# Slot table and one-hot rows of a mixture-of-experts stage in bf16 parts instead of f32

### Which function is being tuned?

```python
logits = (hf @ router_w + router_b).astype(jnp.float32)
top_vals, top_idx = lax.top_k(logits, TOP_K)
gates = jax.nn.softmax(top_vals, axis=-1)
...
dest = pad_start[e_sorted] + jnp.arange(A) - grp_start[e_sorted]
row_token = jnp.full((P,), N, dtype=jnp.int32).at[dest].set(tok_sorted.astype(jnp.int32))
...
xs = x_pad[row_token].reshape(n_blk, EXPERT_BLOCK, D)

def expert_block(args):
    xb, e = args
    return _clamped_swiglu(xb, w1[e], b1[e], w2[e], b2[e])

ys = lax.map(expert_block, (xs, block_expert)).reshape(P, D)
y_assign = ys[dest] * g_sorted[:, None].astype(ys.dtype)
out = jax.ops.segment_sum(y_assign, tok_sorted, num_segments=N)
```

### What was edited?

The table holds eight bf16 columns per entry in place of four f32 ones. The three values are first made in f32 in a staging area, and then each is cut into bf16 parts: row and token in two, the gate in three, and the eighth column is zero. The one-hot rows are written as bf16. TensorE multiplies bf16 by bf16, eight columns for each token tile. After it, VectorE adds the columns in pairs (a reduction over two), waits for that, and then makes the three values from the sums.

```diff
--- before.py
+++ after.py
@@ -211,7 +211,9 @@
         bend = view(51, NE)
         bstart = routing[:, 864:896]
         slot_no = arena[:, 63 * 256 + 128:64 * 256]
-        vtab = view(55, NT * NE * 4).rearrange("p (t e c) -> p t e c", t=NT, c=4)
+        vtab = view(55, NT * NE * 4).bitcast(BF16).rearrange("p (t e c) -> p t e c", t=NT, c=8)
+        hot_b = view(52, NT * P // 2).bitcast(BF16).rearrange("p (t s) -> p t s", t=NT)
+        stage = routing[:, 256:640].rearrange("p (c t e) -> p c t e", c=3, t=NT)
         egf = sb("egf", [P, MAXBLK])
         egi = sb("egi", [P, MAXBLK], U32)
         bendi = sb("bendi", [P, NE + 2], U32)
@@ -1005,7 +1007,7 @@
 
             every = [P, NE, TOPK]
             asg = cst[:, C_ASG:C_ASG + NT * TOPK].rearrange("p (t k) -> p t k", t=NT)
-            tab_r, tab_g = vtab[:, :, :, 0], vtab[:, :, :, 2]
+            tab_r, tab_g = stage[:, 0, :, :], stage[:, 2, :, :]
 
             def route(t):
 
@@ -1024,11 +1026,11 @@
                 link(V.tensor_reduce(tab_r[:, t, :], tmp4[:, t, :, :], AX.X, ALU.add))
                 dve.wait_ge(s["v_memb"], t + 1)
                 V.scalar_tensor_tensor(tab_r[:, t, :], memb[:, t, :], -float(EMPTY), tab_r[:, t, :], ALU.mult, ALU.add)
-                link(V.tensor_scalar(vtab[:, t, :, 1], memb[:, t, :], cst[:, C_TOK + t:C_TOK + t + 1], None, ALU.mult))
+                link(V.tensor_scalar(stage[:, 1, t, :], memb[:, t, :], cst[:, C_TOK + t:C_TOK + t + 1], None, ALU.mult))
 
             for t in range(NT):
                 if t == NT - 1:
-                    V.memset(vtab[:, :, :, 3], 0.0)
+                    V.memset(vtab[:, :, :, 7], 0.0)
                     link(V.tensor_copy(slot_no, cst[:, C_SLOT:C_SLOT + P]))
                     dve.wait_ge(s["c_mod12"], 3)
                     route(0)
@@ -1085,6 +1087,15 @@
             link(V.tensor_tensor(gk, gk, gsum[:, :, None].to_broadcast([P, NT, TOPK]), ALU.mult))
             link(V.tensor_tensor(eq4[:], eq4[:], gk[:, :, None, :].to_broadcast([P, NT, NE, TOPK]), ALU.mult))
             link(V.tensor_reduce(tab_g, eq4[:], AX.X, ALU.add))
+
+            for c in range(2):
+                V.tensor_copy(vtab[:, :, :, 2 * c], stage[:, c, :, :])
+            link(V.tensor_copy(vtab[:, :, :, 4], tab_g))
+            for c in range(2):
+                V.tensor_tensor(vtab[:, :, :, 2 * c + 1], stage[:, c, :, :], vtab[:, :, :, 2 * c], ALU.subtract)
+            link(V.tensor_tensor(tab_g, tab_g, vtab[:, :, :, 4], ALU.subtract))
+            link(V.tensor_copy(vtab[:, :, :, 5], tab_g))
+            link(V.tensor_tensor(vtab[:, :, :, 6], tab_g, vtab[:, :, :, 5], ALU.subtract))
             dve.wait_ge(s["v_tables"], 1)
 
             last_b = dve.value_load(bendi[0:1, NE:NE + 1], min_val=0, max_val=MAXBLK - 2)
@@ -1093,7 +1104,7 @@
 
                 e = dve.value_load(egi[0:1, bass.ds(g, 1)], min_val=0, max_val=NE - 1)
                 dve.wait_ge(b_tab, g)
-                V.tensor_tensor(hot, slot_no[:, None, :].to_broadcast([P, NT, P]),
+                V.tensor_tensor(hot_b, slot_no[:, None, :].to_broadcast([P, NT, P]),
                                 pos[:, :, bass.ds(e, 1)].to_broadcast([P, NT, P]), ALU.is_equal).then_inc(b_hot, 1)
                 dve.wait_ge(b_hot, g + 1)
                 V.tensor_scalar(slot_no, slot_no, float(P), None, ALU.add).then_inc(b_chain, 1)
@@ -1101,9 +1112,11 @@
 
             def table(g):
                 dve.wait_ge(b_tab, g + 1)
-                V.tensor_scalar(idx_out[:, bass.ds(g, 1)], ps[:, 6, 0:1], float(EMPTY), None, ALU.add)
-                V.tensor_scalar(cur_tok[:], ps[:, 6, 1:2], float(EMPTY), None, ALU.add)
-                V.tensor_copy(gcol[:, bass.ds(g, 1)], ps[:, 6, 2:3]).then_inc(b_idx, 1)
+                V.tensor_reduce(st[:, 152:156], ps[:, 6, 0:8].rearrange("p (c j) -> p c j", j=2), AX.X, ALU.add).then_inc(b_sum, 1)
+                dve.wait_ge(b_sum, g + 1)
+                V.tensor_scalar(idx_out[:, bass.ds(g, 1)], st[:, 152:153], float(EMPTY), None, ALU.add)
+                V.tensor_scalar(cur_tok[:], st[:, 153:154], float(EMPTY), None, ALU.add)
+                V.tensor_tensor(gcol[:, bass.ds(g, 1)], st[:, 154:155], st[:, 155:156], ALU.add).then_inc(b_idx, 1)
 
             def select(dst, g, signal):
                 V.tensor_tensor(dst[0:96, :], cst[0:96, C_PM:C_PM + 1].to_broadcast([96, P]),
@@ -1529,7 +1542,7 @@
                 if not first:
                     pe.wait_ge(b_xL, g)
                 for t in range(NT):
-                    last = T.matmul(ps[:, 6, 0:4], hot[:, t, :], vtab[:, t, bass.ds(e, 1), :].rearrange("p e c -> p (e c)"),
+                    last = T.matmul(ps[:, 6, 0:8], hot_b[:, t, :], vtab[:, t, bass.ds(e, 1), 0:8].rearrange("p e c -> p (e c)"),
                                     start=(t == 0), stop=(t == NT - 1))
                 last.then_inc(b_tab, 1)
 
```

More of the change, by code:

```diff
@@ L259, in build @@
         (b_hot, b_tab, b_idx, b_gat, b_xps, b_xH, b_xL, b_sig, b_hread, b_act, b_aps, b_aH, b_aL, b_yev, b_sca,
-         b_selA, b_selB, b_chain, b_cur, b_one, b_issued) = (sem("b_" + n) for n in (
+         b_selA, b_selB, b_sum, b_chain, b_cur, b_one, b_issued) = (sem("b_" + n) for n in (
              "hot", "tab", "idx", "gat", "xps", "xH", "xL", "sig", "hread", "act", "aps", "aH", "aL", "yev",
-             "sca", "selA", "selB", "chain", "cur", "one", "issued"))
+             "sca", "selA", "selB", "sum", "chain", "cur", "one", "issued"))
         f_ld, f_pair, f_sum, f_sq, f_sd, f_o, f_zero, f_hot, f_turn, f_hotT, f_y, f_last, f_clear, f_base = (sem("f_" + n) for n in (
```

### What did one profiled run look like?

One profiled execution on the slowest core, in us unless ns is written; L12 is line 12 of the kernel. 1 busy time (PEld: TensorE's weight loads), 2 busy tenths in 40 slices (PEclk: granted clock), 3 DMA queues, 4 the chain that ended last, 5 costly groups with the idle time before them and its releaser, 6 DMA issues.

```text
span 1630.8 us, 22664 instructions
## 1 busy us (share of the span) xinstructions
PE 1543.1 (95%) x6975; PEld 1220.7 (75%) x6976; DVE 1400.9 (86%) x1175; ACT 1030.6 (63%) x834; POOL 175.2 (11%) x133
## 2 busy tenths in 40 slices
PE   1899998589999999999999999999999999999997
PEld 1555577568888888888888888888888888888874
DVE  4398766669999999999999999999999999999987
ACT  1113744247777777777777777777777777777762
POOL 1001642000000000000100000000100000000110
PEclk9798979679999999999999999999999999999999
DMA  9933430767888883788888888789888884888855
GB/s 338 412 122 113 171 107 40 297 216 300 360 361 361 363 361 144 314 362 355 358 358 356 359 360 357 325 345 372 361 361 372 364 368 176 324 332 355 359 218 245
DMA packets 80051, 494.23 MB, mean 303 GB/s; under 512 B 13714, under 2 KB 14454, under 8 KB 26172
## 3 DMA queue, kind: packets, MB, share of 16 engines
q1 hardware_dynamic: 48908, 331.15, 49.7%
q10 hardware_dynamic: 19008, 138.42, 21.2%
q0 software_dynamic: 12112, 24.37, 4.3%
HBM read 489.15 MB, written 25.44 MB: 316 GB/s over the span
## 4 chain that ended last, share of the span: by engine, by line
PE 86%; DVE 7%; DMA 4%; issue 1%; SPq 1%; ACT 1%; DVEq 0%; ACTq 0%; POOLq 0%
PE ps L1566 31%; PE ps L1595 23%; PE ps L1569 15%; DMA w_slots<-in_w_mod 3%; DVE arena L864 2%; PE ps L1560 2%; PE ps L1549 2%; PE ps L1542 2%; PE ps L1427 2%; PE ps L1305 2%; PE ps L1532 2%; PE ps L1308 1%; PE ps L1585 1%; DVE arena L823 1%; PE ps L1341 1%
## 5 line engine op out<-in xcount | busy, mean ns | idle before, releaser
L715 ACT ACTIVATE w_ring<-w_slots 128x2048 fp32r<-128x2048 f32 x272 | 521.7, 1919 | 257.9 <-PE ps L1569 172.5
L1115 DVE TENSOR_TENSOR w_ring<-w_slots,w_ring 128x2048 fp32r<-128x2048 f32 x272 | 616.7, 2287 | 75.6 <-ACT w_ring L715 71.7
L1566 PE MATMUL ps<-w_ring,xT 128*128 128x512 f32 x2176 | 556.7, 398 | 0.0
L1566 PEld LDWEIGHTS ps<-w_ring,xT 128*128 128x128 f32 x2176 | 406.4, 189 | 86.0 <-issue 0.6
L1595 PE MATMUL ps<-w_ring,aT 128*128 128x512 f32 x1632 | 384.6, 395 | 0.0
L1595 PEld LDWEIGHTS ps<-w_ring,aT 128*128 128x128 f32 x1632 | 308.0, 189 | 67.3 <-issue 0.3
L1121 DVE TENSOR_TENSOR w_ring<-w_slots,w_ring 128x2048 fp32r<-128x2048 f32 x136 | 308.2, 2286 | 25.6 <-ACT w_ring L719 25.6
L719 ACT ACTIVATE w_ring<-w_slots 128x2048 fp32r<-128x2048 f32 x136 | 261.1, 1922 | 63.5 <-PE ps L1569 53.6
L1569 PE MATMUL ps<-w_ring,xT 128*128 128x512 f32 x1088 | 292.9, 391 | 0.0
L1569 PEld LDWEIGHTS ps<-w_ring,xT 128*128 128x128 f32 x1088 | 205.3, 189 | 44.3
L486 POOL DMA_INDIRECT ys_scratch<-arena,cur_out x33 | 63.9, 1938 | 904.5 <-ACT arena L710 904.5
(11 more groups left out here) (259 smaller groups left out, 1236.8 us busy)
## 6 DMA issues: line engine op xcount, KB each, us to landing
w_slots<-in_exp_w SPq DMA_DIRECT2D x260, 1024.0 KB, 10.0
w_slots<-in_exp_w ACTq DMA_DIRECT2D x132, 1024.0 KB, 7.4
w_slots<-in_w_mod SPq DMA_DIRECT2D x16, 1024.0 KB, 18.6
w_slots<-in_w_in SPq DMA_DIRECT2D x8, 1024.0 KB, 21.0
w_slots<-in_w_mod SPq DMA_DIRECT2D x16, 512.0 KB, 5.3
w_slots<-ys_scratch SPq DMA_DIRECT2D x4, 2048.0 KB, 11.0
w_slots<-in_w_out SPq DMA_DIRECT2D x4, 1024.0 KB, 4.8
arena<-in_x SPq DMA_DIRECT2D x1, 2048.0 KB, 14.6
```

What stands on the lines that cost most here:

```text
L715: nc.scalar.activation(w_ring[:, (k + off) % NRING, HI, :], w1_slots[:, k, :], ACT.Copy).then_inc(h_w1, 1)
L1115: V.tensor_tensor(w_ring[:, r, LO, :], w1_slots[:, k, :], w_ring[:, r, HI, :].bitcast(F32), ALU.subtract).then_inc(d_w1, 1)
L1566: T.matmul(ps[:, n, :], xT[:, x, k, :], w_ring[:, r, HI, 512 * n:512 * n + 512], start=False, stop=False)
```

### What were the times without the change?

| | us |
|---|---|
| median of 3 runs | 1630.12 (1626.22 to 1632.92) |
| the profiled execution's own time | 1632.63 |
| its span in the trace | 1630.8 |
| PE (matmul) busy | 1543.1 (95%) |
| DVE (VectorE) busy | 1400.9 (86%) |
| ACT (ScalarE) busy | 1030.6 (63%) |
| share of PE in the chain that ended last | 86% |

### Did it help?

Change in run time: -1.4%.

The changed kernel takes 1607.35 us (median of 4 runs, 1605.81 to 1608.91), against 1631.52 us for the kernel before (4 runs, 1626.22 to 1633.02): a ratio of 0.9858 with a 95% interval of 0.9831 to 0.9884, so 24 us or 1.4% faster (by the interval, 19 to 28 us).

What follows compares the result with a forecast made beforehand. The prediction took TensorE to set the pace: 0.59 us less for each of 34 tables, 20 us in all, against 2 us once for splitting the table, so 1630 - 20 + 2 = 1612 us, range 1605 to 1622 us.

Steps and rivals of the forecast that it cites:

- TensorE sets the pace there: Steady middle blocks: TensorE's work follows without a gap around the table, so one table costs TensorE 1.01 us.
- Four bf16 loads cost 0.42 us: Table product on TensorE: four bf16 passes replace eight, sized at 0.42 us, removing 0.59 us from each of 34 tables.
- The cut costs 1.5 to 2 us once: Ahead of the first one-hot: splitting the table takes eight small operations of 0.15 to 0.25 us, 1.5 to 2 us once.
- The added sum falls into VectorE's idle time: VectorE after the table: sum of pairs with its wait, some 0.25 us, fits in 1.05 us idle before the next low part.
- The one-hot comparison with a bf16 output is unchanged: One-hot rows for the table: writing the comparison's output as bf16 was taken to leave its cost unchanged.
- Faster transfers follow: Weight transfers in this stage: they should keep up with the shorter time, since no engine waited for one; no size given.

### Why was the prediction right, and which terms were off?

**The outcome and its cause.** The change was forecast to save 18 us and saved 24 (1631.5 to 1607.4 us, ratio 0.9858, interval 0.9831 to 0.9884). The main cause is TensorE's time for one slot table, which stands in an otherwise unbroken stream of products (counted from the end of the load before it to the start of the load behind it): it fell from 1.04 to 0.35 us, and the block from 36.83 to 36.12 us. Over 34 blocks that is 24.1 us. When the table stayed at four bytes but went through in one pass instead of two (as fp32r, a four-byte type), the block was 36.38 us and the kernel 14 us faster than before. So of the 0.71 us per block the halved passes give 0.45, and bf16 brings the other 0.26.

**"TensorE sets the pace there": right.** The forecast read this from loads that followed each other without a gap over a table. In the trace after, the whole block moved up by what the table gave up, and with each table computed twice it grew by just the 0.10 us of the added passes.

**"Four bf16 loads cost 0.42 us": the wrong size for a right step.** The forecast took 0.105 us per load from the bf16 loads of the bias product, two of which cover 0.21 us. They belong to products of 512 columns, and start 0.11 us apart (0.21 us less the 0.10 us that one lasts); the table's loads, for products of eight columns, start 0.025 us apart. One load lasts about as long in both, 99 and 96 ns. That the number of columns makes the difference is the likely reason; no run varied it alone. With twice as many passes the kernel took 1610.61 us, 3.3 us more; 0.025 us 4 x 34 times is 3.4 us. What the forecast did not have is 0.26 us of idle time ahead of the first bf16 load behind the fp32r products. The trace before has the same 0.26 us ahead of the bf16 bias loads of each block's first product (line 1560, at 807.26 us), so it could be read there beforehand. The two together, the idle time and the four passes, are 0.35 us, counted from the end of the load before; that it is near 0.42 is luck. The stretch before, counted so, is 1.04 us and not 1.01. So each block gave 0.69 to 0.71 us and not 0.59: 24 us and not 20.

The Trainium skill, "TensorE: Matmul & The Clock Gate", section "Weight-path perf modes — Fast Weight Load (FWL) and DoubleRow", says that weight loads run fast where there are 128 weights and the type is not FP32, about twice as fast as measured on trn2. The traces agree in size: 96 ns for one bf16 load, 192 ns for f32 and 191 ns for fp32r. No run here shows which path the loads took. The same page, section "Wait — 56ns, not 53.3ns?", states that small matmuls never start closer than about 25 ns; the pass added in the run with the doubled table cost 0.025 us, which agrees.

**"The cut costs 1.5 to 2 us once": right in kind, half the size.** Eight operations of 128 elements per partition were priced at 0.15 to 0.25 us each, which makes 1.2 to 2 us, and took 3.7 us together, 0.45 to 0.73 us for those that stand alone in the trace. The first table came 3.8 us later. With the cut alone added to the kernel before, the time rose by 2.7 us in the medians (3.4 by the ratio, 1.5 to 5.2). In its trace 0.9 us of the delay did not reach the first product, mostly because VectorE had 0.8 us of idle time behind the first gather, which the delay used up.

**"The added sum falls into VectorE's idle time": right, but the margin is not the one named.** The forecast set 0.25 us against 1.05 us of idle time. A shorter table also brings ScalarE's next high part forward (by 0.72 us against VectorE's work), so both eat the same slack: after the change VectorE's next low part starts 0.03 us behind the high part, with no idle time left. That this is not yet a cost was shown by doing the sum twice: 1606.91 us and the same 36.12 us per block, since VectorE still waits 0.43 us for ScalarE ahead of the following part.

**"The one-hot comparison with a bf16 output is unchanged": right.** It takes 0.68 us in the steady blocks of both kernels.

**The whole.** 24.1 us of gain less 3 us at the start is 21 us; the measured gain is 24 us, with an interval of 19 to 28 us, and against the 13 later executions of the kernel before (median 1630.10 us) it is 22.8 us. The forecast missed the gain in the blocks by 4 us and the cost at the start by 1 us, and the two partly cancel: that is luck. The two profiled executions differ by 26.4 us, more than that sum. The rest is, in the main, TensorE's clock. The first two blocks took 70.25 us before and 64.99 us after, of which the tables explain 1.4 us and leave some 3.8 us, and the last product gave 1.2 us more: 21 + 3.8 + 1.2 is 26 us. In the profiled execution before, it was granted 0.66 of full speed from 360 to 370 us, in the one after 1.00, behind the same 3.1 us of idle time ahead of the second block. Around the start of the last product it had 0.66 before (1583.86 to 1593.86 us) and 0.83 after (1559.45 to 1569.45 us), behind 2.94 us of idle time in both, and its 48 loads covered 13.11 and 12.29 us. In three of the runs with one thing changed, the doubled table, the doubled sum and the cut alone, the stretch from 360 to 370 us had 0.83. That stretch in both kernels:

```profile
360.00:370.00 10.00, 7.69 (x21) 5.52 (x22) 9.78 (x8) 6.87 (x6) 0.00 (x0) 0.66 0.45 136
```

is the row of before (busy us of PE, PEld, DVE, ACT and POOL, then the granted clock, the DMA share and GB/s), and

```profile
360.00:370.00 10.00, 7.06 (x34) 4.93 (x32) 9.78 (x9) 8.77 (x7) 0.00 (x0) 1.00 0.28 110
```

that of after. A difference of 3 to 5 us between two single traces of this kernel can therefore be the clock; whether the change shifts it in the mean is open, since the medians are not fine enough to tell.

**"Faster transfers follow": right.** The expert weights moved at the same number of issues in 34 x 0.71 us less time, and no engine's wait for them appears in the steady stage of either trace.

### What carries over to other kernels?

Where TensorE streams without a gap, a small product in the middle costs the kernel all the time that TensorE spends on it. Here, with four or eight columns, that was set by the number and type of its passes: about 0.13 us per f32 pass (1.01 us for eight), 0.15 us per fp32r pass, 0.025 us per bf16 pass with 0.26 us once. Read such a price from the start of the neighbours' loads on both sides, and not from the loads of a wider product. A one-hot or a selection matrix is exact in bf16, so a product by it can be kept exact by cutting the other operand into bf16 parts. The parts add columns instead of passes; four passes of eight columns cost 0.10 us here. Before adding work to an idle gap of another engine, ask what else will shrink that gap: the same change may move both its ends. Ask too whether a third engine works in that gap, as GpSimd's gather does here.

### What did the runs show of the hardware?

- Behind fp32r products the first bf16 load waited for 0.26 us, whatever followed: once ahead of four loads and once ahead of eight. fp32r and f32 loads at the same place had no such wait (0.03 us), nor had the bf16 bias loads behind f32 transposes (795.81 us in the trace before).
- VectorE operations on 128 elements per partition took 0.29 us with f32 next to each other, and 0.45 to 0.73 us in the cut, where the bf16 elements lie eight apart. Which of spacing and type costs the time wasn't tried.
- GpSimd's instruction for the gather (L480 before, L482 after) took 1.02 us in the median before and 2.36 us after, and its transfer landed after 9.9 us instead of 8.3. In the kernel before it began 0.20 us ahead of VectorE's next low part, in the kernel after 0.83 us behind its start; with the cut alone, where VectorE kept its gap, it was 1.02 us in the median again. Where it began during a low part, it ended 0.9 us after the end of that part, in 33 of the 34 gathers of the kernel after (in one block 809.38 + 2.36 against 808.55 + 2.29), in 33 of 34 with each table computed twice, and in all 34 with the table in fp32r, where it began 0.26 us behind the start and took 2.93 us. So it lasted as if it could not finish until VectorE's operation had; which resource the two share isn't shown.
- In the kernel after that cost nothing, but by a margin of 1 to 2 us: the rows landed 9.9 us after the instruction began (10.4 at most), and TensorE needed them some 11 us after it. Without a gap between VectorE's low parts it can cost: with the table in fp32r, three low parts followed each other in the second block without one (369.94 to 376.62 us), the instruction took 6.63 us and ended 0.9 us after the third, and TensorE waited 4.85 us for the rows.
